# Four edits to a hybrid-attention layer on eight cores: rotary copies at the border, summed latent turns, the order of the end, and squares summed as two rounded halves

## The chip, the cores and the metric

The kernel runs on the eight cores of one Trainium2 chip. Each core computes 256 of the 2048 tokens (every eighth token), from inputs of its own, and no core exchanges anything with another. The metric is the device time in microseconds (us) of the slowest core; lower is better.

## What is computed

One layer with float32 inputs and a float32 result. `x` is 2048 tokens by 1024.

```python
h = _rmsnorm(x, g_mix)
p = h @ w_in      # fq, fk, fv (512 each), 8 gate logits, q latent 256, kv latent 128, rotary key 32
# group A, 8 heads x 64: causal softmax attention with the bias logcum[q] - logcum[k],
#   where logcum is the running sum of log_sigmoid(gate logit + b_f)
# group B, 8 heads: cq = _rmsnorm(q_lat, g_q) @ w_q_up;  ckv = _rmsnorm(kv_lat, g_kv) @ w_kv_up
#   rotary part of 32 beside 64 plain columns; mask by chunks of 64 tokens
x = x + concat(o_fox, o_mla) @ w_o
h2 = _rmsnorm(x, g_mlp)
x = x + square(relu(h2 @ w_ff1)) @ w_ff2
out = _rmsnorm(x, g_final)
```

`_rmsnorm` divides each token by the root of the mean of its squares plus 1e-6 and multiplies by a gain.

## The kernel before

The program has four stages, written as functions. Each hands a block of instructions to every engine, and each engine runs its own list in order; they meet only at semaphores. The order of the work is thus written out by hand, engine by engine, and an instruction that waits holds everything behind it on its engine.

**Precision.** A float32 product is made of rounded operands (type fp32r): each matrix is split into a rounded high half (ScalarE, ACT) and the rest (VectorE, DVE), and `product` issues three matmuls (hi·hi, hi·lo, lo·hi) at L237. A matmul of plain float32 operands shows in the trace as two instructions.

**`project`, to about 268 us.** Every core projects all 2048 tokens' keys, values and latents, in blocks of 256 tokens (n = 1 to 8), and its own 256 tokens' queries first (n = 0). TensorE (PE) goes through a block as: `lm_part` (latent, rotary key and gate columns, 48 matmuls), `sums(n)`, `k_part` (96 matmuls), two `v_part`, `latent_sums(n)`. In block 2 `sums(2)`, `latent_sums(1)` and the sum for the query latent stand after the first half of the keys. In the last block `latent_sums(8)` stands after the first half of the keys.
- The squares of x: ACT squares (L384), GpSimd (POOL) adds them up in `add_squares` (L339): three additions of 512 columns into `lanes`, then one of 256 into `total`. `sums(n)` multiplies `total` by a matrix of ones in plain float32 (L740), which sums over the partitions. This runs one block ahead of the PE.
- The latent's squares: DVE `read_latent` (L571) writes `lat_raw`, ACT `latent_square` (L417) squares it, `latent_sums` multiplies by ones (L740).
- DVE per block: `low` (L509, four for the block after), `variance` (L539) and `inverse` (L547 to L550), `read_latent`, `rotary_key` (L584 to L588), `read_keys` (L597), `gate_sums` (L644 to L650), and `variance`, `inverse` and `norm_latent` (L627 to L630) for the latent.
- POOL also makes the low halves of the keys (`low_keys`, L360).

**The border, 268 to 291 us.** `fox` takes over while the last value block is projected. PE: the last `v_part` with six chunks of head 0's maximum (L1290) between its parts, `absorb_heads` (L1380), `row` (L1304), `absorb_heads` again, then `scores(0)` and `scores(1)` (L1343, L1345). ACT's list there is: the last values (L252), `rotary_high(0)` (two copies, L1152), `high_absorbed(0)` and `(1)` (L1140), `exponentials(0)` and `(1)` (L1136), `repeat_keys(1)` (L1112). DVE's list is `low_absorbed(0)`, `(1)` (L1196), `mask_scores(0)`, `(1)` (L1255). `scores(1)` needs `low_absorbed(0)`, since it writes the same bank. `scores(2)` needs `exponentials(0)`. POOL does `rotary_rest(0)` and a memset, then waits for `exponentials(3)` and prepares the other four heads (L1103, L1071, L1084, L1086); ACT's `turn_queries(1)` (L1146) needs the first of these.

**`fox`, group A's attention, to about 392 us.** For each head h, four units u: `scores`, DVE mask, ACT exponential, `weigh` (L1370). Between the four `weigh` of a unit stand the chunks of `beside[h, u]`: maxima for the next head (L1290), maxima for group B (`lat_max`, L1298 and L1299), rows of maxima, and one `lat_turn` in unit 2. Each chunk writes one of two banks, which DVE must read (L1209, L1214, L1223, L1243) before the next but one may be written. A `lat_turn` transposes four 128x128 tiles of the latent by four PE transposes (L1314): for even h the high half, which DVE copies out (L1243), for odd h the low half, which DVE adds (L1241). Eight turns make four groups of four tiles of `latt`.

**`latent`, to about 465 us,** is group B's attention. **`finish`** is the output projection and the feed-forward part. Its end: the last three hidden tiles A, B, C are multiplied in twelve parts of three matmuls (L1985) in the order of `LAST_PARTS`; DVE adds each finished quarter to x2 (`add_last`, L1946), ACT squares it with a sum (L1841), DVE makes the variance (L1951, L1954), ACT a first guess of its inverse root (L1845, L1847), DVE one Newton step (L1960 to L1963). DVE scales the first half (L1968) and ACT the second (L1852), which POOL has multiplied by the gain before (L1860). SyncE (SP) issues four stores (L1773), in order.

```python
    LAST_PARTS = [(A, 0, 0), (A, 0, 1), (B, 0, 0), (B, 0, 1), (A, 1, 0), (B, 1, 0),
                  (C, 0, 0), (C, 0, 1), (C, 1, 0), (A, 1, 1), (B, 1, 1), (C, 1, 1)]
```

## Time and profile before

| what | value |
|---|---|
| times of three runs | 686.34, 687.54, 703.56 us (median 687.54) |
| the profiled execution, slowest core | 686.26 us |
| its span, from the first to the last instruction | 684.3 us (core 7; the others 681.3 to 684.2) |
| busy of the span: PE, DVE, ACT, POOL | 658.7, 474.3, 319.2, 96.7 us |
| mean granted TensorE clock of core 7 | 0.986 of full speed |

The span is one execution by the hardware profiler; 2.0 us of the execution's own time lie around it. Busy time is a sum of instructions, and matmuls overlap in it, so PE's share says that it seldom stands still, not how fast it is. Line numbers (L237) are of the kernel; a helper's line stands for all its callers. "issue" in a chain is time in which nothing that the profile shows was waited for. Names of tiles are the program's, and a tile is often used for several things: `p_sums_home` holds lanes, total, variances and later exponentials, `k_work_raw` holds x, exponentials and at the end x2.

### The profile page before, as it was taken

Reading aid. Unit: us, or ns where it says so; the run is one execution under the profiler, and the core shown is the slowest. Engines: PE = TensorE matmul, PEld = TensorE weight load, DVE = VectorE, ACT = ScalarE, POOL = GpSimd, SP = SyncE. Lnnn points to the kernel's source line nnn. Section 1 sums busy time; section 2 is a strip of 40 time slices with the busy share of each in tenths; the row PEclk is TensorE's granted clock in tenths of the full one; section 3 lists DMA queues with packets and bytes.
Section 4 is the critical chain, followed back from the end, with each engine's and each line's share of the span. In section 5 each row is a group of like instructions: output and inputs, shape, how many; then the busy total and the mean of one; then the engine's idle time right before and its main releaser. Section 6 shows DMA issues by size and latency. Waiting matters only on the chain.

```text
span 684.3 us, 10670 instructions; the slowest of 8 cores (681.3 to 684.3 us)
## 1 busy us (share of the span) xinstructions
PE 658.7 (96%) x4102; PEld 574.8 (84%) x4102; DVE 474.3 (69%) x854; ACT 319.2 (47%) x519; POOL 96.7 (14%) x73
## 2 busy tenths in 40 slices
PE   4989999999999999899999999999999999999995
PEld 4979998989999898688888867668799999999994
DVE  5569887759576685588888787769665555555544
ACT  5656544445343463553443244433556444444443
POOL 1225322313323105230000011000000000000001
PEclk9999999999999999899999999999999999999998
DMA  7984453432533419455454041102557555565521
GB/s 202 249 236 118 107 117 99 104 89 72 111 105 76 121 41 173 117 128 123 95 119 100 1 153 62 63 0 96 181 158 242 186 185 185 185 185 185 185 93 61
DMA packets 71090, 87.35 MB, mean 128 GB/s; under 512 B 37240, under 2 KB 55608, under 8 KB 70392
## 3 DMA queue, kind: packets, MB, share of 16 engines
q1 hardware_dynamic: 71041, 86.68, 46.1%
q8 instruction: 32, 0.52, 0.3%
q14 instruction: 17, 0.14, 0.1%
HBM read 72.90 MB, written 13.80 MB: 127 GB/s over the span
## 4 chain that ended last, share of the span: by engine, by line
PE 87%; DVE 6%; DMA 3%; ACT 2%; issue 0%; SPq 0%; DVEq 0%; ACTq 0%
PE psum L237 32%; PE psum L1985 29%; PE psum L1645 5%; PE psum L1659 5%; PE psum L1370 4%; PE psum L1298 2%; DMA p_raw_rest<-w_kv 2%; PE psum L1343 2%; PE psum L1345 2%; PE psum L1290 2%; PE psum L1299 2%; PE psum L740 1%; PE psum L735 1%; DMA k_work_raw<-x_own_t 1%; DVE f_part_max L1209 1%; DVE p_steps L1214 1%
## 5 line engine op out<-in xcount | busy, mean ns | idle before, releaser
L237 PE MATMUL psum<-k_work_hi,p_wk_hi 128*128 128x256 f32 (+1 forms) x384 | 111.1, 289 | 2.4 <-DVE p_wk_lo L521 2.4
L237 PE MATMUL psum<-k_work_hi,p_wk_lo 128*128 128x256 f32 (+1 forms) x384 | 108.1, 282 | 0.0
L237 PE MATMUL psum<-k_work_lo,p_wk_hi 128*128 128x256 f32 (+1 forms) x384 | 107.8, 281 | 0.0
L1869 DVE TENSOR_TENSOR c_w_lo<-k_w_raw,c_w_hi 128x1024 fp32r<-128x1024 f32 x48 | 58.5, 1222 | 31.5 <-ACT c_w_hi L1784 31.5
L237 PEld LDWEIGHTS psum<-k_work_hi,p_wk_hi 128*128 128x128 f32 (+1 forms) x384 | 69.7, 182 | 4.4 <-DVE p_wk_lo L521 3.8
L237 PEld LDWEIGHTS psum<-k_work_lo,p_wk_hi 128*128 128x128 f32 (+1 forms) x384 | 69.6, 181 | 0.6
L237 PEld LDWEIGHTS psum<-k_work_hi,p_wk_lo 128*128 128x128 f32 (+1 forms) x384 | 69.6, 181 | 0.0
L237 PE MATMUL psum<-k_value_hi,k_work_hi 128*128 128x512 f32 x128 | 51.4, 402 | 0.0
L1985 PE MATMUL psum<-k_work_hi,c_w_hi 128*128 128x256 f32 x176 | 50.1, 284 | 0.5 <-DVE k_work_lo L1874 0.5
L237 PE MATMUL psum<-k_value_hi,k_work_lo 128*128 128x512 f32 x128 | 50.5, 395 | 0.0
L1784 ACT ACTIVATE c_w_hi<-k_w_raw 128x1024 fp32r<-128x1024 f32 x48 | 49.1, 1048 | 2.1 <-DVE k_work_raw L1578 1.1
L1985 PE MATMUL psum<-k_work_lo,c_w_hi 128*128 128x256 f32 x176 | 50.0, 284 | 0.0
L1985 PE MATMUL psum<-k_work_hi,c_w_lo 128*128 128x256 f32 x176 | 49.9, 284 | 0.0
L509 DVE TENSOR_TENSOR k_work_lo<-k_work_raw,k_work_hi 128x512 fp32r<-128x512 f32 x36 | 43.6, 1254 | 3.0 <-ACT k_work_hi L380 2.7
L1796 ACT ACTIVATE c_relu<-psum 128x256 f32<-128x256 f32 x32 | 12.2, 383 | 66.9 <-PE psum L1985 66.9
L1530 ACT ACTIVATE m_e_full<-psum 128x512 f32<-128x512 f32 (+5 forms) x48 | 21.6, 485 | 40.8 <-PE psum L1645 25.9
L1860 POOL TENSOR_TENSOR k_q_raw<-k_work_raw,k_latt 128x512 f32<-128x512 f32 x2 | 2.6, 1280 | 256.0 <-DVE k_work_raw L1946 256.0
L1578 DVE TENSOR_TENSOR k_work_raw<-k_work_raw,m_e_full 128x512 f32<-128x512 f32 (+5 forms) x48 | 27.6, 602 | 15.1 <-ACT m_e_full L1530 14.7
L1869 DVE TENSOR_TENSOR k_w_first_lo<-k_w_raw,k_w_first_hi 128x1024 fp32r<-128x1024 f32 x22 | 26.8, 1222 | 14.9 <-ACT k_w_first_hi L1784 14.9
L1659 PE MATMUL psum<-m_e_full,k_latt 128*128 128x512 f32 (+5 forms) x96 | 36.7, 494 | 0.1
L1645 PE MATMUL psum<-k_value_hi,k_lat_hi 128*128 128x512 f32 (+5 forms) x96 | 36.0, 457 | 0.0
L1136 ACT ACTIVATE k_work_raw<-psum 128x1024 f32<-128x1024 f32 (+1 forms) x16 | 14.6, 919 | 45.7 <-DVE psum L1255 45.7
(265 smaller groups left out, 1829.2 us busy)
## 6 DMA issues: line engine op xcount, KB each, us to landing
k_w_raw<-w_ff SPq DMA_DIRECT2D x64, 512.0 KB, 4.5
k_work_raw<-x_t SPq DMA_DIRECT2D x32, 256.0 KB, 4.0
feat<-k_latt SPq DMA_DIRECT2D x32, 256.0 KB, 4.2
v_dram<-p_raw_rest SPq DMA_DIRECT2D x16, 256.0 KB, 3.8
k_w_raw<-w_o SPq DMA_DIRECT2D x8, 512.0 KB, 5.3
p_raw_rest<-w_kv SPq DMA_DIRECT2D x5, 612.0 KB, 6.5
p_wk_hi<-feat SPq DMA_DIRECT2D x4, 512.0 KB
p_wk_lo<-feat SPq DMA_DIRECT2D x4, 512.0 KB, 6.3
```

Of the source, the lines that this page charges most:

```text
L237: op = nc.tensor.matmul(out, w[i], a[j], start=start and k == 0, stop=stop and k == 2, skip_group_check=shared)
L509: nc.vector.tensor_tensor(act_lo[:, n % 2, cols(q, XC), :], x_sb[:, q, :, :], hi, ALU.subtract).then_inc(x_ready, 1)
L1136: nc.scalar.activation(e_full[i % E_SLOTS][:, :, seen], src, ACT.Exp).then_inc(exped, 1)
L1290: last = nc.tensor.matmul(out, of_head(qa_all, h)[0:ROWS, cols(t, P)], keys_hi[h % 2][0:ROWS, c, :], start=True, stop=True)
L1370: last = nc.tensor.matmul(o_ps[0:HD + ONES, s, lo:OWN], value_tile(s, j), e_full[i % E_SLOTS][:, b, lo:], start=j == 0, stop=j == KT - 1)
L1530: last = nc.scalar.activation(e_full[:, i % SLOTS, bank, used], s_ps[:, (i + 1) % 2, bank, used], ACT.Exp)
L1578: last = nc.vector.tensor_tensor(total, total, part, ALU.add)
L1645: last = nc.tensor.matmul(out, w, a, start=k == 0, stop=k == 3 and not masked)
L1659: last = nc.tensor.matmul(out, turned[:, j, :], heads(e_full[:, i % SLOTS, bank, 0:GROUP * (P - lo)]), start=j == 0, stop=j == (t + 1) * P ...
L1784: nc.scalar.activation(w_hi[i % RING], raw[:, i % RAW, :], ACT.Copy).then_inc(w_high, 1)
L1869: nc.vector.tensor_tensor(w_lo[i % RING], raw[:, i % RAW, :], w_hi[i % RING].bitcast(F32), ALU.subtract).then_inc(w_ready, 1)
L1985: op = nc.tensor.matmul(out, w[i], a[j], start=start and k == 0, stop=stop and k == 2)
```

## The change

- **Rotary copies.** `rotary_high(0)` moves behind `exponentials(1)` on ACT. DVE does `low_absorbed(i)` and `mask_scores(i)` alternately. DVE's wait for the stored keys goes.
- **Latent turns.** POOL adds high and low halves of the latent into `latt` (four additions of 128x512) after its `rotary_rest(0)` and ahead of its work for the other four heads; it waits for `abs_ready` and for the stored keys. Only odd heads turn, four tiles each, from `latt` in place, and DVE only copies. Four of eight turns go.
- **The end.** C's first two parts move ahead of the parts (A, 1, 0) and (B, 1, 0). POOL's gain products go to DVE (`gain_second`). ACT's list alternates between the two row tiles, and ACT issues the stores of the second halves itself.
- **Squares as two rounded halves.** POOL adds `total`, then the same sum again into a rounded half, then subtracts for the second half (three operations of 256 columns in the place of one). It waits for `sums(n-1)` ahead of the second, as these halves have one buffer. ACT squares the latent twice, once rounded; DVE subtracts (`low_square`, behind `rotary_key`). Both sums are then two rounded matmuls in the place of one plain one. The query latent's sum stays plain.

```diff
             pool.wait_ge(summed, first + QTR - 1)
-            if n >= 2:
-
-                pool.wait_ge(sums_done, n - 1)
-            add(total[:, n % 2, :], lanes[:, 0, :], lanes[:, 1, :]).then_inc(summed, 1)
+            add(total[:, n % 2, :], lanes[:, 0, :], lanes[:, 1, :])
+            if n >= 1:
+                pool.wait_ge(sums_done, n)
+            add(total_halves[:, 0, :], lanes[:, 0, :], lanes[:, 1, :]).then_inc(total_step, 1)
+            pool.wait_ge(total_step, n + 1)
+            nc.gpsimd.tensor_tensor(total_halves[:, 1, :], total[:, n % 2, :], total_halves[:, 0, :].bitcast(F32),
+                                    ALU.subtract).then_inc(summed, 1)
...
             act.wait_ge(lat_in, n)
-            if n > 2:
-                act.wait_ge(lat_sums_done, n - 2)
+            if n > 1:
+                act.wait_ge(lat_sums_done, n - 1)
+            nc.scalar.activation(lat_sq_halves[:, 0, :], lat_raw[:, n % 2, :], ACT.Square)
...
+        def low_square(n):
+            dve.wait_ge(lat_squared, n)
+            nc.vector.tensor_tensor(lat_sq_halves[:, 1, :], lat_sq[:, n % 2, :], lat_sq_halves[:, 0, :].bitcast(F32),
+                                    ALU.subtract).then_inc(lat_sq_split, 1)
...
+        def rounded_over_partitions(out, halves):
+            nc.tensor.matmul(out, ones[:, :].bitcast(F32R), halves[:, 0, :], start=True, stop=False)
+            return nc.tensor.matmul(out, ones[:, :].bitcast(F32R), halves[:, 1, :], start=False, stop=True)
...
-            over_partitions(out, [total[:, n % 2, :]]).then_inc(sums_done, 1)
+            rounded_over_partitions(out, total_halves).then_inc(sums_done, 1)
...
-            pe.wait_ge(lat_squared, n)
+            pe.wait_ge(lat_sq_split, n)
...
+        pool.wait_ge(abs_ready, 2)
+        for b in range(2):
+            pool.wait_ge(p.k_stored[b], 32 * LAST)
+        for part in range(KT // 4):
+            nc.gpsimd.tensor_tensor(keep["latt"][:, cols(part, 4), :].rearrange("p t c -> p (t c)"),
+                                    lat_hi[:, cols(part, HALF)].bitcast(F32), lat_lo[:, cols(part, HALF)].bitcast(F32),
+                                    ALU.add).then_inc(lat_whole, 1)
...
+        for g in range(2):
+            high_absorbed(g)
+        exponentials(0)
+        exponentials(1)
         act.wait_ge(p.rope_added, 4)
         rotary_high(0)
-        for g in range(2):
-            high_absorbed(g)
-        for i in range(2):
-            exponentials(i)
         repeat_keys(1)
...
-        for g in range(2):
-            low_absorbed(g)
         for i in range(2):
+            low_absorbed(i)
             mask_scores(i)
...
-    LAST_PARTS = [(A, 0, 0), (A, 0, 1), (B, 0, 0), (B, 0, 1), (A, 1, 0), (B, 1, 0),
-                  (C, 0, 0), (C, 0, 1), (C, 1, 0), (A, 1, 1), (B, 1, 1), (C, 1, 1)]
+    LAST_PARTS = [(A, 0, 0), (A, 0, 1), (B, 0, 0), (B, 0, 1), (C, 0, 0), (C, 0, 1),
+                  (A, 1, 0), (B, 1, 0), (C, 1, 0), (A, 1, 1), (B, 1, 1), (C, 1, 1)]
...
+            act.wait_ge(act_scaled, t + 1)
+            act.dma_start(out[cols(t, P), cols(1, HALF)], x2[:, t, cols(1, HALF)]).then_inc(act_stored, 16)
+
+        for half in range(2):
+            final_square(0, half)
+        first_guess(0)
+        final_square(1, 0)
+        scale_second(0)
+        final_square(1, 1)
+        first_guess(1)
+        scale_second(1)
...
-        add_last(0)
+        add_last(0, 0)
+        add_last(0, 1)
+        gain_second(0)
         last_variance(0)
-        add_last(1)
+        add_last(1, 0)
         last_inverse(0)
+        scale_last(0)
+        add_last(1, 1)
+        gain_second(1)
         last_variance(1)
-        scale_last(0)
         last_inverse(1)
         scale_last(1)
```

## Rows read from the trace of the kernel before

**Rows 1.** The page: the chain that ended last, by engine.
```profile
PE 87%; DVE 6%; DMA 3%; ACT 2%; issue 0%; SPq 0%; DVEq 0%; ACTq 0%
```
**Rows 2.** Busy time by stretch: PE, PEld, DVE, ACT, POOL, then clock, DMA share, GB/s.
```profile
50.80:264.40 213.60, 213.60 (x1437) 196.72 (x1436) 163.81 (x314) 102.51 (x179) 63.97 (x48) 1.00 0.41 99
...
283.20:289.90 6.70, 6.70 (x21) 5.00 (x21) 4.30 (x11) 2.44 (x3) 0.00 (x0) 0.50 0.16 34
```
**Rows 3.** Chain that ended last, in the projection: start, us, what.
```profile
73.34 1.73 PE psum L740 x8
...
121.43 5.63 PE psum L237 x48
127.06 0.43 PE psum L740 x2
```
**Rows 4.** Timeline of one projection block on POOL and DVE: start, us, engine, line.
```profile
160.18 1.08 POOL L339 TENSOR_TENSOR p_sums_home<-p_sums_home 128x256 f32<-128x256 f32 x1
...
167.66 0.42 DVE L588 TENSOR_TENSOR k_krs<-p_steps,k_krs 32x256 fp32r<-32x256 f32 x1
...
179.66 0.42 DVE L539 TENSOR_SCALAR p_sums_home<-psum 128x256 f32<-128x256 f32 x1 [6.35 <-PE psum L740]
```
**Rows 5.** The last block: DVE's timeline, then PE in the chain.
```profile
248.13 0.41 DVE L588 TENSOR_TENSOR k_krs<-p_steps,k_krs 32x256 fp32r<-32x256 f32 x1
...
249.43 0.43 PE psum L740 x2
```
**Rows 6.** Chain that ended last, across the border.
```profile
274.88 0.69 ACT p_raw_rest L252
275.59 1.06 ACT k_qr L1152
...
277.74 1.03 ACT k_value_hi L1140
278.80 2.35 DVE k_value_hi L1196 x2
...
281.52 1.03 ACT k_work_raw L1136
```
**Rows 7.** PE's timeline at the border: its two pauses, in brackets.
```profile
280.07 0.36 PE L1343 MATMUL psum<-p_wk_hi 67*128 67x192 f32 x1 [1.14 <-DVE k_value_hi L1196]
...
282.60 0.36 PE L1343 MATMUL psum<-p_wk_hi 67*128 67x192 f32 x1 [1.38 <-ACT k_work_raw L1136]
```
**Rows 8.** POOL and DVE side by side; ACT's next need of POOL.
```profile
296.55 2.36 POOL L1086 TENSOR_TENSOR k_qr<-k_q_raw,k_qr 32x1024 fp32r<-32x1024 f32 x1
...
296.62 0.69 DVE L1214 CUSTOM_DVE_ANT_0 p_steps<-psum,p_trig 128x512 f32<-128x512 f32 x1
...
299.63 1.06 ACT L1146 ACTIVATE p_wk_lo<-p_wk_hi 64x1024 fp32r<-64x1024 f32 x1
```
**Rows 9.** The chain at a turn of head 0, and PE's row behind it.
```profile
297.73 0.69 DVE k_latt L1243
...
380.65 0.45 PE psum L1314 x4
```
**Rows 10.** The end: PE's last parts and DVE's last addition in the chain, timeline rows.
```profile
667.85 4.93 PE psum L1985 x21
...
675.68 1.38 DVE k_work_raw L1946 x2
...
677.14 1.26 POOL L1860 TENSOR_TENSOR k_q_raw<-k_work_raw,k_latt 128x512 f32<-128x512 f32 x1 [1.47 <-DVE k_work_raw L1946]
677.15 1.26 DVE L1961 TENSOR_TENSOR c_small<-c_small 128x1 f32<-128x1 f32 x1
...
680.40 0.75 DVE L1968 SCALAR_TENSOR_TENSOR k_work_raw<-k_work_raw,c_small,k_latt 128x512 f32<-128x512 f32 x1
```
**Rows 11.** The four stores: ns min/median/max of the issue, and to landing.
```profile
L1773 SPq DMA_DIRECT2D out<-k_work_raw x4: 333/370/447, 679.7 to 681.6; - x4
...
DMA to landing us min/median/max: 2.1/2.2/2.4
```

More of the change, by code:

```diff
@@ L949, in fox @@
             beside[h, 1] += lat_max[:3]
-            beside[h, 2] += lat_max[3:] + [("lat_turn", h, 0)]
+            beside[h, 2] += lat_max[3:] + [("lat_turn", h // 2, 0)] * (h % 2 == 1)
         else:
@@ L953, in fox @@
             beside[h, 1] += lat_max[3:]
-            beside[h, 2] += [("lat_turn", h, 0)]
+            beside[h, 2] += [("lat_turn", h // 2, 0)]
         if h + 2 < HEADS:
@@ L1770, in _ @@
         for t in range(TT):
-            for half, done in ((0, scaled), (1, act_scaled)):
-                sp.wait_ge(done, t + 1)
-                sp.dma_start(out[cols(t, P), cols(half, HALF)], x2[:, t, cols(half, HALF)]).then_inc(stored, 16)
-        sp.wait_ge(stored, 16 * TT * 2)
+            sp.wait_ge(scaled, t + 1)
+            sp.dma_start(out[cols(t, P), cols(0, HALF)], x2[:, t, cols(0, HALF)]).then_inc(stored, 16)
+        sp.wait_ge(stored, 16 * TT)
+        sp.wait_ge(act_stored, 16 * TT)
     @block.scalar
@@ L1835, in _, with final_square, first_guess @@
         assert done == len(stream)
-        for t in range(TT):
-            for half in range(2):
-                act.wait_ge(final_in, 2 * t + half + 1)
-                if t or half:
-                    act.wait_ge(summed, TT + 2 * t + half)
-                nc.scalar.activation(junk[:, cols(half, HALF)], x2[:, t, cols(half, HALF)], ACT.Square,
-                                     accum_out=half_sums[:, t, half:half + 1]).then_inc(summed, 1)
+        def final_square(t, half):
+            act.wait_ge(final_in, 2 * t + half + 1)
+            if t or half:
+                act.wait_ge(summed, TT + 2 * t + half)
+            nc.scalar.activation(junk[:, cols(half, HALF)], x2[:, t, cols(half, HALF)], ACT.Square,
+                                 accum_out=half_sums[:, t, half:half + 1]).then_inc(summed, 1)
+        def first_guess(t):
             act.wait_ge(dev_in, t + 1)
@@ L1847, in _, with scale_second @@
             nc.scalar.activation(guess, guess, ACT.Exp, scale=-0.5).then_inc(guess_done, 1)
-        for t in range(TT):
+        def scale_second(t):
             act.wait_ge(gained, t + 1)
@@ L1941, in _, with add_last, gain_second @@
             done = min(done + 2, len(stream))
-        def add_last(t):
-            for half in range(2):
-                dve.wait_ge(y_done, 2 * t + half + 1)
-                part = x2[:, t, cols(half, HALF)]
-                nc.vector.scalar_tensor_tensor(part, y_ps[:, t, half, :], small[:, FACTOR, t:t + 1], part, ALU.mult,
-                                               ALU.add).then_inc(final_in, 1)
+        def add_last(t, half):
+            dve.wait_ge(y_done, 2 * t + half + 1)
+            part = x2[:, t, cols(half, HALF)]
+            nc.vector.scalar_tensor_tensor(part, y_ps[:, t, half, :], small[:, FACTOR, t:t + 1], part, ALU.mult,
+                                           ALU.add).then_inc(final_in, 1)
+        def gain_second(t):
+            dve.wait_ge(final_in, 2 * t + 2)
+            nc.vector.tensor_tensor(x_own[:, t, cols(1, HALF)], x2[:, t, cols(1, HALF)], last_gain[:, cols(1, HALF)],
+                                    ALU.mult).then_inc(gained, 1)
         def last_variance(t):
```

37 lines of the change are left out of this document (14 added, 23 removed).

## The prediction

> **What bounds the kernel now.** I read the page first, then the stages, the chain of waits, and the timelines of the places that the diff touches. PE is busy for 658.7 of 684.3 us and the chain that ended last runs over it for 87% [rows 1]. So an edit pays where it takes instructions from PE or shortens a place where PE stands; work taken from another engine pays nothing by itself. The reader is to see four places.
>
> In the projection, from 50.8 to 264.4 us, PE never pauses: 213.60 busy of 213.60, while DVE has 49.8 us left and POOL 149.6 [rows 2]. The sums over partitions stand in its chain at 0.43 us each, next to rounded matmuls of the same 256 columns [rows 3].
>
> At the border PE waits for a chain over ACT and DVE: values, rotary copies, absorbed copies, subtractions, exponential [rows 6]. It ends with pauses of 1.14 and 1.38 us, the last before 282.60 [rows 7], and a little later, from 283.2 to 289.9 us, the granted clock is 0.50, the lower of the two levels [rows 2].
>
> In group A's attention PE and DVE run head to head, DVE reading what PE writes [rows 9]. At the end, PE's last matmul ends about 676.3 and the span at 684.3; between them lies a chain over DVE and ACT and the stores [rows 10, 11].
>
> **Part 1, squares as two rounded halves.** A plain sum is 0.43 us on PE. 48 rounded matmuls take 5.63 us, so one takes 0.117 and the two halves 0.235 [rows 3]: 0.195 less for each sum. There are nine sums of x and eight of the latent. `sums(0)` runs before 42.9 us, while weights are still awaited, and gives nothing. `sums(1)` is in the chain at 50.4 us; of the four sums at 73.34 (1.73 us for eight instructions) two change, the query latent's two parts do not; then six of x and seven of the latent. That is 1 + 2 + 6 + 7 = 16, and 16 x 0.195 = 3.1 us off the path.
>
> What it adds lies beside PE. POOL gets two operations of 256 columns a block, 1.08 each by the row of the one there [rows 4], 2.2 us a block, of which POOL is busy less than a third [rows 2]. In the block shown, `total` is ready at 161.3; with the halves at 163.5, and `sums` needs it a block later, at about 185. The new wait of POOL is for the sum before, which in this block is done at about 156.4, so it holds nothing; in block 3 POOL comes at about 72.3 and the sum before stands at 73.34, so it waits some 1.3 us, with only `low_keys(2)` behind it, which starts at 84. DVE gets 0.42 us a block, the price of a subtraction of 256 columns, behind L588 at 168.1. ACT has squared the latent long before, as it starts when `lat_raw` lands, four DVE operations earlier; its second square is another 0.42. `latent_sums` of that block stands at about 179.2 [rows 4]. So 11 us are left in a middle block. The last block is the tight one: L588 ends at 248.54, the new subtraction at 249.0, and PE arrives at 249.43 [rows 5]. PE and DVE both hang on the sum before, DVE's path gets 0.45 longer and PE's does not: 0.4 us of room. I count no wait, and give 0.5 us for what the start and this place may lose; bounds 0 and 4 (a pause of 1 us there and a low clock behind it, as at the border).
>
> POOL and DVE share something: at 677.15 a DVE operation on one column takes 1.26 us, just as long as the POOL addition that began 0.01 before it [rows 10]. But at 296.62 DVE reads PSUM for 0.69 us, as long as ever, in the middle of a POOL subtraction of 2.36 [rows 8]. So two more POOL operations hold at most two DVE operations on SBUF, about 1 us each: 2.2 us a block beside the 0.42, for seven blocks 18 us, where DVE has 49.8 left [rows 2]. The Trainium skill ("SBUF — State Buffer", section "Who interferes with whom") has the pair of ports as a lock held for the whole instruction, against a DVE operation with both inputs in SBUF or in a two-port mode. It speaks against this change, which puts eighteen more POOL operations and eight more such DVE operations into one stage; by that rule, nothing more than the delays just counted. If the lock held for every DVE operation, it would be the third rival below; rows 8 speak for the narrow form.
>
> **Part 2, the rotary copies.** Before, ACT goes on from 275.57 with two copies of 1.06, and the first absorbed copy starts at 277.74 [rows 6]. The first absorbed bank is done on PE at about 276.15. So after the change `high_absorbed(0)` runs 276.2 to 277.2, and `(1)`, whose bank is done at 277.7, to 278.8. DVE subtracts the first at 277.3 to 278.5 (half of 2.35 [rows 6]), masks `scores(0)` at 279.0 to 279.4, subtracts the second to 280.6 and masks `scores(1)` to 281.1. `exponentials(0)` can start at 279.45 and take 1.03: `scores(2)` starts at 280.55 where it started at 282.60 [rows 7], 2.05 us earlier. What hides the copies now: they run at 281.9 to 284.0 and `repeat_keys` to 285.9; `lat_max(0)` needs the first at about 287 and `exponentials(2)` is late only for a PE beyond 289.
>
> The pause before `scores(2)` falls from 1.38 to about 0.6, and the one before `scores(1)` goes almost wholly. Before the clock fell PE had stood for 2.5 of some 4 us; now it would stand for 0.6. I take it that the clock holds. The stretch from 283.2 to 289.9 is one of six maxima, where DVE needs 0.75 each and a mask, 4.9 us, so not PE's half but DVE sets the other bound: 6.5 us instead of 8.1 from `scores(2)` to the next row of maxima, 1.5 more. Sum 3.5 us; bounds 2.0 (the clock falls as before) and 4.3.
>
> **Part 3, latent turns.** Four turns go. On PE each is 0.45, on DVE 0.69 [rows 9] and about 0.05 to the next. Behind the turn PE waits 0.2 us for DVE, so both lists matter here: the gain is between 0.45 and 0.74 a turn, and I take 0.5, nearer to PE's row: 2.0 us, bounds 1.7 and 3.0. The four that stay cost what they did, as DVE's addition is as long as its copy. POOL's four additions, 1.26 each for this size [rows 10], run from about 280.7 to 286; its next work waits for `exponentials(3)` at about 288 anyway, and ACT needs it only at 299.6 [rows 8]. So they cost nothing; they would from some 10 us of delay on.
>
> **Part 4, the end.** The last twelve parts take 0.70 us each and start at 667.85 [rows 10]. C's hidden tile is ready at about 669.65, and C's first part now comes at 670.66: no wait on PE. Row tile 0 is whole at 672.1 instead of 673.5, its variance, root and scaling run between the parts, and DVE is free at about 676.6, 0.25 after the last part lands. `add_last(1,1)` to 677.3, the gain product beside ACT's square to 678.05, variance 678.45, guess 678.95, step 679.75, scaling 680.55. Before, the held L1961 and the first tile's steps stood in this chain, and its scaling began at 680.40 [rows 10] and ended at 681.15: 0.6 less. The last of four stores in SP's list was issued at 681.6 [rows 11]; with the two of a tile from two engines the last leaves one issue (0.37) earlier. Sum 0.95; bounds 0.3 (a first store from ACT is slow, and it stands ahead of a square) and 1.6.
>
> **The sum.** 3.1 + 3.5 + 2.0 + 0.95 - 0.5 = 9.05 us. The profiled execution took 686.26, its span 684.3: the new one would be 677.2, with a span of 675.2. The runs shown have a median 1.3 above it, and the nearer two lie at 686.3 and 687.5, so I add 0.7: about **678.0 us**. Own range by the bounds: 675 to 682.
>
> **The rivals.**
> - *The border's clock falls as before* (for it: a pause of 0.6 us and the plain matmuls of `absorb_heads` stay; against: the pauses shrink to a quarter). Part 2 gives 2.0 instead of 3.5: 679.5.
> - *The rounded sums don't pay* (the last block's `latent_sums` waits for DVE behind `rotary_key`, PE pauses 0.5 to 1 and runs at 1.2 GHz for some 6 us, losing 3; or a pair costs as much as a plain sum). For it: only 0.4 us of room. Against: both lists start from the same sum. 3.1 to 4 us less: 681.5.
> - *POOL and DVE exclude each other for every operation* (slower). The place is the border: four additions of 1.26 stand against the six maxima, which DVE sets. DVE loses 5.0, part 2's 1.5 from the clock goes, and a second stretch at the lower clock loses 3.3: 9.8 against a gain of 9.05, so 687.5 or somewhat above. It decides from 9 us on. Against it: [rows 8].
> - *DVE was the bound of every turn*, and the end gives all: 3.0 and 1.6 in the place of 2.0 and 0.95: 676.3.
>
> **How the numbers follow.** Forecast 0.55, border's clock 0.22, sums don't pay 0.12, exclusion 0.04, more from turns and end 0.07. The range that holds 8 in 10 takes the first two whole and most of the third and the last: 674.0 to 683.0. Over 2% faster would be below 673.8, which no case reaches and which only a sum of upper bounds (3.1 + 4.3 + 3.0 + 1.6 = 12) comes near: 0.06. Over 2% slower is above 701: 0.02. The rest, 0.92, is within 2%, about what a measurement of this kernel can tell from no change; forecast and rivals all but lie there.
>
> **What the profile after would show.** L740's nine and eight pairs gone, and in the chain 0.23 us between blocks where 0.43 stood; PE still without a pause from 50 to 264, and the end of the projection 3 us earlier. `scores(2)` 5 us earlier than 282.60 by the clock of the span, and the granted clock of the next 7 us at 1.0. Four turns of 0.69 on DVE and periods of the even heads 0.5 shorter. From PE's last matmul to the end of the span 7.0 instead of 8.0 us. Wrong would be: a pause of PE ahead of a rounded sum, with DVE or POOL as its releaser; a clock of 0.50 after 280; ACT waiting for POOL at `turn_queries(1)`; DVE operations on PSUM held as long as a POOL addition.

## The result, and the profile after

The changed kernel takes 0.9893 of the time before (95% interval 0.9855 to 0.9931). Its profiled execution took 680.45 us with a span of 678.6, where the forecast of 678.0 for the whole had 677.2 and 675.2 for them, and the one before had 686.26 and 684.3. On another chip, beside its own runs of before (median 687.46), it took 677.75 us in the median of 4 and the ratio was 0.9874 (0.9852 to 0.9895). By the first ratio, 686.94 before becomes 679.6 us. (In two of the first four runs the cores of one die show a lower clock and the run takes 693 to 695 us; the ratios leave such runs out.)

The time of the kernel is that of the slowest of eight cores, and the cores differ by 7 us now. So I cut each core's trace at six matmuls that every kernel here has, and compare piece by piece. The table is worked out from the traces (starts of matmuls, mean of the eight cores): the first latent sum of squares; the first matmul of `absorb_heads`; the first `lat_max` matmul; the first matmul of the latent stage; the first of the last stage; the last one; the end of the span.

```
                     start   projection  border  group A  latent   last    end    mean
                     to sum  to absorb   to max  att.     stage    stage          span
before               73.31   201.40      16.05   101.51   101.79   180.30  8.70   683.06
after                73.59   198.80      12.09   100.34   101.84   180.55  7.47   674.67
difference           +0.28   -2.60       -3.96   -1.17    +0.05    +0.25   -1.23  -8.39
```

The projection's 201.40 and 198.80 are the same on all eight cores to 0.05. The start's are not: 72.5 to 74.2 before, 70.9 to 76.4 after. The last stage takes 180.0 us, or 181.5 on cores whose granted clock falls once near 490 us: two cores before, three after, one in the second profile of the changed kernel. The slowest cores of the two profiles are core 7 of before (684.3: start 73.6, last stage 181.5) and core 2 of the changed kernel (678.6: start 76.4, last stage 181.4), so the spans differ by 5.7 us and not by 8.4: the late start takes 2.8 of it back.

The page of the changed kernel, its chain by engine, for [rows 1]:

```profile
PE 85%; DVE 6%; DMA 5%; ACT 2%; issue 1%; POOL 1%; SPq 0%; DVEq 0%; ACTq 0%
```

Busy time of core 2 by stretch (PE, PEld, DVE, ACT, POOL, clock, DMA share, GB/s), the same stretches as [rows 2]:

```profile
53.20:264.40 211.20, 211.20 (x1428) 195.01 (x1428) 168.05 (x321) 104.40 (x187) 76.77 (x62) 0.99 0.36 99
...
283.20:289.90 6.70, 6.52 (x37) 5.22 (x38) 5.99 (x16) 3.68 (x4) 4.70 (x5) 1.00 0.44 99
```

PE is busy without a pause in the first, as before. In the second PE did 37 matmuls where the kernel before did 21, at a granted clock of 1.00 (2.4 GHz) where it was 0.50. POOL works there for 4.70 of 6.70 us and DVE for 5.99: they run side by side.

Core 2's chain that ended last, in the projection (start, us, what), for [rows 3]:

```profile
48.53 0.74 POOL p_sums_home L341
49.27 1.14 POOL p_total_halves L341
50.41 0.07 issue
50.48 1.27 POOL p_total_halves L360
51.76 0.04 issue
51.80 0.38 PE psum L759
...
76.49 0.12 PE psum L760
76.61 0.12 PE psum L759
76.73 0.12 PE psum L760
76.85 0.86 PE psum L755 x4
...
123.27 0.12 PE psum L759
123.39 0.12 PE psum L760
```

A rounded pair takes 0.24 us where 0.43 stood (0.12 and 0.12; L755 is the query latent's sum, left plain). But at 51.80 a sum stands in the chain behind three POOL operations, a wait that the prediction had not counted.

The last block's DVE and chain, for [rows 5]:

```profile
248.55 0.41 DVE L600 TENSOR_TENSOR k_krs<-p_steps,k_krs 32x256 fp32r<-32x256 f32 x1
249.00 0.43 DVE L591 TENSOR_TENSOR p_lat_sq_halves<-p_lat_sq,p_lat_sq_halves 128x256 fp32r<-128x256 f32 x1
...
249.85 0.12 PE psum L759
```

The subtraction ends at 249.43 and PE arrives at 249.85: the 0.4 us of room is there, and PE does not wait.

The border on core 2: ACT, DVE and POOL from their timelines, then PE's two pauses, for [rows 6] and [rows 7]:

```profile
278.06 1.03 ACT L1167 ACTIVATE k_value_hi<-psum 128x1024 fp32r<-128x1024 f32 x1 [0.62 <-PE psum L1396]
279.68 1.02 ACT L1163 ACTIVATE k_work_raw<-psum 128x1024 f32<-128x1024 f32 x1 [0.59 <-DVE psum L1275]
...
281.98 2.12 ACT L1179 ACTIVATE k_qr<-k_q_raw 32x1024 fp32r<-32x1024 f32 x2
```

```profile
279.21 0.43 DVE L1275 TENSOR_TENSOR psum<-psum,k_fox_mask 128x256 f32<-128x256 f32 x1 [0.48 <-PE psum L1361]
279.55 1.21 DVE L1223 TENSOR_TENSOR k_value_hi<-psum,k_value_hi 128x1024 fp32r<-128x1024 f32 x1
...
283.62 0.69 DVE L1241 CUSTOM_DVE_ANT_0 p_steps<-psum,p_raw_rest 128x512 f32<-128x512 f32 x1
...
284.26 0.69 DVE L1241 CUSTOM_DVE_ANT_0 p_steps<-psum,p_raw_rest 128x512 f32<-128x512 f32 x1
...
284.90 0.69 DVE L1241 CUSTOM_DVE_ANT_0 p_steps<-psum,p_raw_rest 128x512 f32<-128x512 f32 x1
```

```profile
280.85 4.99 POOL L1124 TENSOR_TENSOR k_latt<-k_lat_hi,k_lat_lo 128x512 f32<-128x512 f32 x4 [1.56 <-DVE k_value_hi L1223]
```

```profile
280.75 0.36 PE L1359 MATMUL psum<-p_wk_hi 67*128 67x192 f32 x1 [0.71 <-ACT k_work_raw L1163]
283.08 0.50 PE L1307 MATMUL psum<-k_work_hi,p_wk_hi 67*128 67x512 f32 x1 [0.26 <-DVE f_part_max L1236]
```

ACT goes from the absorbed copy to the exponential with 0.59 us between, and the rotary copies (x2, 2.12) stand behind, at 281.98. That is 5.41 us behind the row's transposes (276.57); the prediction's 281.9 lies 5.56 behind the row of the kernel before (276.34). The pause of 1.14 us before `scores(1)` is gone, the one of 1.38 before `scores(2)` is 0.71, and a small one of 0.26 stands before the third maximum. POOL's four additions take 1.25 each from 280.85 on, and DVE's reads of PSUM beside them are 0.69, as long as ever, one every 0.64.

The end on core 2, ACT and its queue, then the stores (issue in ns min/median/max), for [rows 10, 11]:

```profile
673.67 0.20 ACT L1864 ACTIVATE c_small<-c_small 128x1 f32<-128x1 f32 x1
674.74 0.72 ACT L1870 ACTIVATE k_work_raw<-k_q_raw,c_small 128x512 f32<-128x512 f32 x1 [0.86 <-DVE c_small L1988]
675.49 0.36 ACTq L1873 DMA_DIRECT2D out<-k_work_raw  x1
```

```profile
L1788 SPq DMA_DIRECT2D out<-k_work_raw x2: 343/343/343, 671.7 to 675.5; - x2
L1873 ACTq DMA_DIRECT2D out<-k_work_raw x2: 357/367/377, 671.8 to 675.5; - x2
```

The last two stores are issued together at 675.5, from two queues, 3.1 us ahead of the end of the span; before, the last of four was issued at 681.6, 2.7 us ahead of it. The second scaling of ACT, which starts at 674.74 here, stood on core 7 of the kernel before at:

```profile
680.46 0.72 ACT L1852 ACTIVATE k_work_raw<-k_q_raw,c_small 128x512 f32<-128x512 f32 x1 [0.32 <-DVE c_small L1963]
```

### The profile page after: what moved, and what is told of

Read it like the earlier page. It is cut to its first block, busy times and chain, and to the rows that moved or that the text cites. A ratio compares the mean times of both kernels' runs of the same rounds, so it can differ in the third digit from the quotient of the medians.

```text
span 678.6 us, 10679 instructions; the slowest of 8 cores (671.4 to 678.6 us)
## 1 busy us (share of the span) xinstructions
PE 652.2 (96%) x4086; PEld 568.9 (84%) x4086; DVE 479.0 (71%) x861; ACT 321.5 (47%) x527; POOL 117.6 (17%) x93
## 4 chain that ended last, share of the span: by engine, by line
PE 85%; DVE 6%; DMA 5%; ACT 2%; issue 1%; POOL 1%; SPq 0%; DVEq 0%; ACTq 0%
PE psum L239 31%; PE psum L2014 28%; PE psum L1661 5%; PE psum L1675 5%; PE psum L1386 4%; PE psum L1315 2%; PE psum L1359 2%; PE psum L1361 2%; DMA p_raw_rest<-w_q 2%; PE psum L1316 2%; PE psum L1307 1%; DMA k_work_raw<-x_t 1%; DMA k_latt<-w_kv 1%; DVE f_part_max L1236 1%; PE psum L750 1%
## 5 line engine op out<-in xcount | busy, mean ns | idle before, releaser
L239 PE MATMUL psum<-k_work_hi,p_wk_hi 128*128 128x256 f32 (+1 forms) x384 | 108.8, 283 | 2.0 <-DVE p_wk_lo L528 1.9
L414 ACT ACTIVATE p_sums_home<-p_sums_home 128x256 f32<-128x256 f32 x18 | 7.5, 414 | 58.5 <-DVE p_sums_home L546 58.5
```

Source lines behind the costliest of these rows:

```text
L239: op = nc.tensor.matmul(out, w[i], a[j], start=start and k == 0, stop=stop and k == 2, skip_group_check=shared)
```

## The experiments

Each is the changed kernel with one thing taken back, unless it says otherwise. The numbers are those of the table above, and kernels are compared piece by piece. On the chip of four of them (x sums plain, old turns, old VectorE order, old border) the granted clock fell in the projection and the last stage of most cores (means of 0.955 to 0.980), so of those runs I use the other pieces, which repeat to 0.1 us on all but three cores (group A, 1.0 to 1.5 us more, in the two kernels with VectorE's old order). Of the whole times only that of part 1 alone has an interval clear of the changed kernel's 0.9855 to 0.9931; what the other kernels show, their pieces show.

### Part 1: the sums

**Both sorts plain.**

```diff
-            rounded_over_partitions(out, total_halves).then_inc(sums_done, 1)
+            over_partitions(out, [total[:, n % 2, :]]).then_inc(sums_done, 1)
-            rounded_over_partitions(lat_sum_ps[:, 0, :], lat_sq_halves).then_inc(lat_sums_done, 1)
+            over_partitions(lat_sum_ps[:, 0, :], [lat_sq[:, n % 2, :]]).then_inc(lat_sums_done, 1)
```

(and the halves on POOL, ACT and DVE left out, with their waits)

> The changed kernel with every sum of squares plain again (part 1 undone, the other three parts kept). Theory: the rounded sums save 0.195 us each from block 2 on (15 of them, 2.9 us) but cost a new wait of 0.3 to 1.9 us ahead of the sum of block 1, so the time from the first latent sum to the absorbed queries grows by 2.9 us against the changed kernel, the time before it shrinks by about 1 us, and the whole is 1.5 to 2.5 us slower than the changed one: ratio to the kernel before 0.992 to 0.993. Rival, the sums gave the full 3.1 and the spread of the start is chance: 3 us slower, 0.994. Rival, the added work on POOL and DVE costs as much as it saves: same time as the changed one, 0.989.

Projection 201.40 on all cores, start 74.49, border 12.10, end 7.46. The rounded sums are worth 2.60 us there, where the theory had 2.9 from 15 sums: from the first latent sum on there are 14, six of x and eight of the latent, 0.186 each. The start did not come 1 us earlier but 0.9 later, within its scatter. Group A's attention is 99.97 instead of 100.34, which no theory had asked for (below). Whole: 0.9896 (0.9862 to 0.9931).

**Part 1 alone**, on the kernel before.

> The kernel before with part 1 alone: both sorts of sums as rounded halves, nothing else changed. Theory: from the first latent sum to the absorbed queries 198.8 instead of 201.4 us on every core where the granted clock stays near 1, with a border of 15 to 17.6 us and a fox stretch of 101.5 us as before; the first latent sum at 72 to 76 us, not later than before by more than 1 us in the mean. Whole: 2.6 us less than before, ratio 0.996. Rival: the wait of the input sums for GpSimd's halves at the start (0.3 to 1.9 us on six of eight cores of the changed kernel) eats it: mean of the first latent sum over 74.5 us and ratio 0.998 to 1.000.

Projection 198.80 on all cores, start 73.47, border 16.37, group A 101.55, end 8.57. Whole: 0.9975 (0.9958 to 0.9992), so 1.7 us of the 2.6 show in the slowest core; the interval, 0.5 to 2.9 us, takes both. The rival's start (over 74.5) did not come.

**The sums of x plain, the latent's rounded.**

```diff
-            rounded_over_partitions(out, total_halves).then_inc(sums_done, 1)
+            over_partitions(out, [total[:, n % 2, :]]).then_inc(sums_done, 1)
```

> The changed kernel, but the sums of squares of the inputs are plain float32 again: GpSimd makes one addition per block and no halves; the latent squares stay rounded halves. From the start of the first latent sum to the absorbed queries, the changed kernel took 198.8 us on all eight cores and the one with both sorts plain 201.4 us. Theory: each rounded sum pays the same 0.19 us, half of the 13 or 14 in that stretch are the inputs', so it becomes 200.0 to 200.2 us. Rival: the gain sits on one sort only (the other waits for its halves), then 198.8 or 201.4 us. Fox stage from the first matmul of a latent maximum to the latent stage: it was 100.34 us on every core with VectorE's latent subtraction in the program and 99.97 us on every core with neither sort rounded. If VectorE's own extra instructions in its stream make the 0.37 us, it stays 100.3 here; if GpSimd's do, it is 100.0. First latent sum: 70.9 to 76.4 us spread as in the changed kernel if the spread comes from the loads, tighter if it comes from GpSimd's three operations.

For the projection this says little: 202.7 and 203.0 us on the two cores with a mean clock of 0.98, where the kernel with old turns, rounded in both sorts, has 201.1 to 201.8 on cores of that clock in the same session. That is some 1.2 us more, as the theory had it, but with the clock in it. The rest is clean: group A 100.33.

**The first two sums of x plain**, so that POOL has one operation there and not three.

```diff
...
+            if n < 2:
+                add(total[:, n % 2, :], lanes[:, 0, :], lanes[:, 1, :]).then_inc(summed, 1)
+                return
...
```

> The changed kernel, but the sums of x of blocks 0 and 1 stay plain, so that POOL has one operation behind the lanes there and not three; from block 2 on all as in the changed kernel. Theory (the wait of PE for POOL ahead of the second sum is the loss of the start): that wait goes on all cores, and the time up to the first latent sum shrinks by about 1 us on average; whole about 1 us less than the changed kernel, ratio 0.987 to 0.988. Rival, the start is set by when the weights and x land: no difference, 0.989, and PE waits for DVE instead.

The wait is gone from all cores, and the start is 73.96, no earlier than the 73.59 with the wait: the rival came, not the theory. Whole: 0.9876 (0.9841 to 0.9911), projection 198.80. PE waits for DVE's low halves of the weights in its place: from 36 us to the first latent sum it waits 1.9 us in the mean of the changed kernel's cores, 0.9 of it for POOL, and 1.8 here, all of it for DVE. Core 0, PE's timeline:

```profile
43.94 0.39 PE L239 MATMUL psum<-k_work_hi,p_wk_hi 128*128 128x256 f32 x1 [1.11 <-DVE p_wk_lo L533]
47.23 0.39 PE L239 MATMUL psum<-k_work_hi,p_wk_hi 128*128 128x256 f32 x1 [0.20 <-DVE p_wk_lo L533]
50.93 0.39 PE L239 MATMUL psum<-k_work_hi,p_wk_hi 128*128 128x256 f32 x1 [0.15 <-DVE p_wk_lo L533]
```

Over all runs with POOL's halves in every block and a clean clock, the mean start is 73.6, 74.7, 73.7, 72.9, 73.5 and 73.7; without (before, both plain, the first two plain, and the tiny operations below) it is 73.3, 74.5, 74.0 and 73.3. Means 73.7 and 73.8: what the new wait costs is below what the start varies by.

### Part 2: the border

**ScalarE's old order**: the first rotary copy ahead of the absorbed copies.

```diff
+        act.wait_ge(p.rope_added, 4)
+        rotary_high(0)
         for g in range(2):
             high_absorbed(g)
         exponentials(0)
         exponentials(1)
-        act.wait_ge(p.rope_added, 4)
-        rotary_high(0)
```

> The changed kernel with the rotary copies of ACT ahead of the absorbed copies again; DVE's interleaving and all other parts are kept. Theory: PE's pauses ahead of the second and third scores come back, the clock falls to 0.50 behind them, and the time from the absorbed queries to the first latent maximum goes from 12.0 back to 15 to 16 us: ratio 0.994 to 0.995. Rival, DVE's new order gives a good part of it: 13.5 to 14.5 us with the clock at 1.0.

**VectorE's old order**: both subtractions ahead of both masks.

```diff
-        for i in range(2):
-            low_absorbed(i)
-            mask_scores(i)
+        for g in range(2):
+            low_absorbed(g)
+        for i in range(2):
+            mask_scores(i)
```

> The changed kernel with VectorE's old order at the border (both low halves of the absorbed queries, then both masks); ScalarE keeps the new order. From absorb_heads to the first latent maximum the changed kernel took 11.9 us with the clock at full speed, and the one with ScalarE's old order 12.8 us where the granted clock held (cores 0 and 2) and 13.9 or 15.3 where it was 0.83 or 0.66 in 280 to 290 us. Theory: VectorE's order is worth 0.8 to 1.2 us by itself and the clock falls on some cores, as it did there: 12.7 to 13.2 us where it holds, 1.1 to 2.4 us more where it does not. Rival (mine at the prediction): the gain belongs to moving the rotary copies, VectorE's order is worth nothing, 11.9 to 12.1 us on every core with the clock at full speed.

**Both old orders.**

> The changed kernel with both old orders at the border. Theory: this undoes all of the border's gain: 15.0 to 17.6 us, mean 16.0, granted clock 0.66 to 0.83 in 280 to 290 us on all cores, as in the kernel before; whole time 4 us above the changed kernel. Rival: another part of the change (GpSimd's latent sums, the stores that no longer are awaited at that place) made some of it; then the mean stays at 14 to 15 us.

PE's pauses at the border: core 0 with ScalarE's old order, core 6 with VectorE's, core 7 with both.

```profile
274.66 0.38 PE L1321 MATMUL psum<-k_ident,f_neg_max 128*1 128x128 f32 x2 [0.20 <-DVE f_neg_max L1250]
278.39 0.36 PE L1359 MATMUL psum<-p_wk_hi 67*128 67x192 f32 x1 [1.13 <-DVE k_value_hi L1223]
279.78 0.36 PE L1359 MATMUL psum<-p_wk_hi 67*128 67x192 f32 x1 [0.25 <-ACT k_work_raw L1163]
```

```profile
276.03 0.38 PE L1322 MATMUL psum<-k_ident,f_neg_max 128*1 128x128 f32 x2 [0.20 <-DVE f_neg_max L1250]
281.25 0.36 PE L1360 MATMUL psum<-p_wk_hi 67*128 67x192 f32 x1 [1.75 <-ACT k_work_raw L1163]
```

```profile
274.95 0.38 PE L1322 MATMUL psum<-k_ident,f_neg_max 128*1 128x128 f32 x2 [0.20 <-DVE f_neg_max L1250]
278.66 0.36 PE L1360 MATMUL psum<-p_wk_hi 67*128 67x192 f32 x1 [1.11 <-DVE k_value_hi L1223]
281.18 0.53 PE L1360 MATMUL psum<-p_wk_hi 67*128 67x192 f32 x1 [1.38 <-ACT k_work_raw L1163]
```

The first line of each is the row's transposes, the last the first matmul of `scores(2)`. Between them lie 5.12 us with ScalarE's old order, 5.22 with VectorE's, 6.23 with both, and 4.18 with neither (core 2 of the changed kernel, 276.57 to 280.75). Before it was 6.26 (core 7, 276.34 to 282.60). So each half is worth 1.0 to 1.1 us of pauses, and they add up to 2.08.

The rest of the border's 4 us is the granted clock of the stretch behind. Windows of 280 to 290 us, cores 0 and 4 of the kernel with ScalarE's old order:

```profile
280.00:290.00 10.00, 9.57 (x58) 7.69 (x58) 7.89 (x21) 3.59 (x4) 8.02 (x6) 1.00 0.53 117
```

```profile
280.00:290.00 10.00, 8.97 (x38) 7.19 (x38) 6.85 (x14) 4.66 (x5) 4.97 (x4) 0.66 0.29 60
```

Core 0 crosses the border in 12.9 us and core 4 in 15.3, with the same pauses ahead of it (1.13 and 0.25; 1.13 and 0.20). The table by kernel:

```
                    row to     border, us       cores with a fall of the
                    scores(2)  min, mean, max   clock at the border
both old (before)   6.3        15.0 16.1 17.6   8 of 8
both old (undone)   6.2        15.1 16.3 17.6   8 of 8
VectorE old         5.2        14.0 14.8 15.5   8 of 8
ScalarE old         5.1        12.8 14.1 15.3   6 of 8
changed             4.2        11.9 12.1 13.0   1 of 8 (again: 0 of 8)
```

With ScalarE's new order alone (the row "VectorE old") the rival, mine at the prediction, had 11.9 to 12.1 us and the clock at full speed; it takes 14.0 to 15.5. With ScalarE's old order the theory had 15 to 16, the rival 13.5 to 14.5 at a clock of 1.0; it takes 12.8 to 15.3, and the clock decides between them. The kernels "both old (undone)" and "VectorE old" ran on the chip with the lower clocks, but so did x sums plain and old turns, which have both new orders, and on their 16 cores the border takes 11.9 to 12.0 us: the fall comes with the pauses.

The new orders do not rule it out. In nine profiles with both (72 cores, the table's two among them) the clock fell at the border on 6 cores, and the border took 13.0 to 14.4 us there; with both old orders it fell on all of 24. Whole: 0.9922 (0.9895 to 0.9948), 0.9924 (0.9898 to 0.9950) and 0.9926 (0.9893 to 0.9959).

### Part 3: the turns

**Eight turns of halves**: POOL's additions left out, and DVE copies the high half and adds the low one, as before.

```diff
-            beside[h, 2] += lat_max[3:] + [("lat_turn", h // 2, 0)] * (h % 2 == 1)
+            beside[h, 2] += lat_max[3:] + [("lat_turn", h, 0)]
```

> The changed kernel with part 3 undone: eight turns of latent halves with VectorE's addition, no additions on GpSimd. Theory: four turns fewer are worth 4 x 0.29 us, so the stretch from the first latent maximum's matmul to the latent stage goes from 100.34 to 101.5 us on every core, and the border stays at 12.0 us, since GpSimd's four additions (6.8 us) lie beside other work. Rival: GpSimd's additions, which now stand beside VectorE's first maxima at the border, slow VectorE there; then the border falls below 11.9 us without them and part of the 1.2 us shows there. Whole: 1.2 us above the changed kernel, ratio to before 0.990 to 0.993.

Group A 101.55, border 11.95: as the theory says, and POOL's additions cost the border nothing. Whole: 0.9896 (0.9867 to 0.9925).

**One turn in the place of four.** The kernel leaves out the first three turns, so twelve of the sixteen tiles of `latt` are not turned and its result is not the layer's. It serves for the time alone. (PE also waits for POOL's sums once, ahead of its ninth unit.)

```diff
-            beside[h, 2] += lat_max[3:] + [("lat_turn", h // 2, 0)] * (h % 2 == 1)
+            beside[h, 2] += lat_max[3:]
```

> The changed kernel with only the last of its four turns of latent sums; the other three are left out, so that twelve tiles of the turned latents are not those of the reference. Eight turns took 101.5 us from the first latent maximum to the latent stage, four 100.34 us, or 99.97 us where VectorE's late mask of 0.35 us at one place (35.9 us into the stretch) is absent. Theory: a turn is worth 0.385 us and the late mask is a thing apart, so it becomes 98.8 us, or 99.2 us if the late mask stays. Rival: a turn is worth the 0.29 us of the plain difference, then 99.5 us. Second rival: VectorE's chain is full behind a removed turn and the three give less than 0.2 us each, then 99.8 us or more.

98.88 us, on every core 98.8 or 98.9. Against 99.97 that is 0.36 a turn, against the eight of before (101.51 - 98.88) / 7 = 0.376. The late mask below is not there.

**A tiny operation of DVE** in the place of each subtraction, sums plain.

```diff
-            nc.vector.tensor_tensor(lat_sq_halves[:, 1, :], lat_sq[:, n % 2, :], lat_sq_halves[:, 0, :].bitcast(F32),
-                                    ALU.subtract).then_inc(lat_sq_split, 1)
+            nc.vector.memset(lat_sq_halves[0:1, 1, 0:1].bitcast(F32), 0.0).then_inc(lat_sq_split, 1)
```

> The changed kernel with both sorts of sums plain, as in the run of that, but VectorE writes one element where it made the low half of the latent squares, once a block, so its stream of instructions has the changed kernel's length. The late mask (VectorE idle for 0.41 us behind its own latent maximum, all scores in, at 35.9 us into the fox stretch) was there on all cores of every kernel with VectorE's low halves and absent without. Theory: it hangs on the place in VectorE's stream, so the stretch is 100.3 us here. Rival: it hangs on the rounding of the sums or on buffers, then 99.97 us. From the first latent sum to the absorbed queries it is 201.4 us either way.

100.34 us, with a projection of 201.40. The mask 35 us into the stretch on core 0 of three kernels: changed, both sums plain, tiny operations.

```profile
316.46 0.43 DVE L1275 TENSOR_TENSOR psum<-psum,k_fox_mask 128x256 f32<-128x256 f32 x1 [0.42 <-DVE f_neg_lat L1250]
```

```profile
324.00 0.43 DVE L1267 TENSOR_TENSOR psum<-psum,k_fox_mask 128x256 f32<-128x256 f32 x1
```

```profile
320.84 0.43 DVE L1269 TENSOR_TENSOR psum<-psum,k_fox_mask 128x256 f32<-128x256 f32 x1 [0.41 <-DVE f_neg_lat L1244]
```

In the first and third DVE stands for 0.4 us behind its own last operation. No other engine releases it: PE's last matmul of those scores had begun 0.73 us before 316.46, where a mask elsewhere begins 0.3 to 0.4 behind it. PE then waits 0.53 for the reduction, where it waits 0.21 elsewhere. The third kernel has the changed one's number of instructions on DVE and none of its rounding. But the eight instructions are not enough by themselves: part 1 alone and the kernel with eight turns have them too, and their group A takes 101.55, as before.

### Part 4: the end

**The last stage's end as before**: the order of the parts, the gain products on POOL, ACT's and DVE's lists, and all four stores from SP.

> The changed kernel with the last stage as it was before (order of the last parts, gain products on POOL, all four stores from SP). Theory: from PE's last matmul's start to the end of the span 8.7 us instead of 7.5, so 1.2 us slower than the changed kernel, everything before it the same: ratio 0.991. Rival, the start and the border explain the whole gain: 7.5 us again.

End 8.60 instead of 7.47; whole 0.9879 (0.9841 to 0.9917). From PE's last matmul to the issue of the last store it is 5.68 us on every core, as before, and 4.30 on every core of the changed kernel; from there to the end of the span 2.9 (3.0 before) against 3.2. The edits of the end were undone together, so no run tells them apart. Core 7, DVE's timeline: the operation on one column that POOL's product holds, as in [rows 10], is back.

```profile
666.53 1.26 DVE L1977 TENSOR_TENSOR c_small<-c_small 128x1 f32<-128x1 f32 x1
```

### The changed kernel once more

> The changed kernel once more, beside the one before. Theory: each core's first latent sum falls anywhere in 71 to 77 us from one execution to the next, since it hangs on when the weights land and not on the change; the other stretches repeat: 198.8, 11.9 to 12.1, 100.34, 101.8, 180 or 181.5, 7.5 us where the granted clock is near 1. Ratio 0.987 to 0.990. Rival: a core keeps its own start (core 2 last at 76.4, core 0 first at 70.9), then the place on the chip sets it.

Start 73.74 (70.7 to 76.2), 198.80, 11.94, 100.33, 101.84, 180.14, 7.46; ratio 0.9874. Core 2 starts at 75.3, core 0 at 74.0, core 6 at 76.2 and core 3 at 70.7 (72.8 and 71.4 in the first profile): the order is partly another.

## Why the prediction was right, and where it was off

Term by term, with what the pieces show (the table of the result, mean of the cores):

```
                     forecast            measured
part 1, the sums     3.1 - 0.5 = 2.6     2.6 in the projection
part 2, the border   3.5                 4.0
part 3, the turns    2.0                 1.2
part 4, the end      0.95                1.2
sum                  9.05                9.0
start +0.3, last stages +0.3             -0.6
mean span            9.05                8.4
```

**Part 1** is right in its count and nearly in its price: the chain has 0.43 before and 0.24 after, 0.19 each. From the first latent sum on there are 14 sums, and they give 2.6 by the starts of matmuls, 0.186 each. The other two, `sums(1)` and `sums(2)`, lie ahead of it: from the one to the first latent sum no core takes less than 23.39 us with plain sums, nor less than 23.01 with part 1 alone, 0.38 for the two. So all sixteen give 3.0 for the forecast 3.1, and that 2.6 stands in both columns is luck: the forecast took 0.5 off for waits, the piece leaves out two sums. The step "I count no wait" failed, by a sign that the prediction had named, a pause ahead of a rounded sum with POOL as its releaser. `sums(1)` waits on six of eight cores, 0.3 to 1.9 us, since POOL has three operations there in a row and that sum is not a block later, as the later ones are. I had looked at the room in block 3 and after and at the last block, and not at the first. It cost nothing that can be seen: with the wait taken away PE waits for the weights' low halves, and the start is the same within its scatter. That leaves the two early sums' 0.38 unseen as well. Part 1 alone has the 2.60 on every core; its whole, 0.9975, takes the term in but does not size it.

**Part 2** came out by the mechanism given. `scores(2)` is 2.08 us earlier behind the row, forecast 2.05; the pause before it is 0.71, forecast 0.6; the clock holds on most cores, as forecast, and that is worth 1.9 and not 1.5. By the clock of the span `scores(2)` comes 4.4 us earlier in the mean (282.3 to 277.9) and not 5: 2.6 and 2.08, less the later start. The step that was off is "DVE needs 0.75 each", which gave 6.5 us from `scores(2)` to the next row of maxima: it is 6.03 (280.75 to 286.78 on core 2; before, 282.60 to 290.68 on core 7, 8.08), as DVE's maxima start 0.64 apart there. The rival in which the clock falls as before came on 6 of 72 cores with both new orders, on six of eight where only DVE's order is new and on all where only ACT's is. Nothing but these counts says how far the border is from it.

**Part 3** is the mis-sized term: "the gain is between 0.45 and 0.74 a turn, and I take 0.5". A turn is worth 0.36 to 0.385, below the lower bound. Its row on PE was read rightly: the four transposes start 0.44 us ahead of the next instruction (300.31 to 300.75 on core 0). But the mask that follows starts 0.35 us behind PE's last scores with a turn and 0.39 without (302.06 and 301.71 in the changed kernel, 304.80 and 304.41 with one turn, core 0), so 0.04 of PE's gain is lost again. That leaves 0.40; the last 0.02 to 0.04 no row here explains. 4 x 0.385 = 1.54. The other 0.37 of the difference to 1.17 is the late mask above. It takes both parts: the eight more instructions on DVE of part 1, and the four turns of part 3. With either undone it is not there.

**Part 4** gave 1.23 for 0.95, inside its bounds. Its two steps, by the rows of core 7 before and core 2 after: from PE's last matmul to ACT's last scaling it is 3.55 us instead of 4.59 (671.19 to 674.74, 675.87 to 680.46), 1.04 less where the forecast had 0.6; from there to the issue of the last store 0.75 instead of 1.09, 0.34 less, forecast 0.37. The forecast had no term for what follows, and there 0.2 is lost: from the issue of the last store to the end of the span it is 3.2 instead of 3.0 in the mean, and the stores take 2.5 to 2.9 us to land in pairs from two queues (core 2) where they took 2.1 to 2.4 from one (core 7 before). What each edit gives of the 1.04 is not shown.

**The rivals.** Exclusion of POOL and DVE for every operation is refuted: four additions lie beside the maxima, which keep their 0.69, and leaving the additions out changes the border by 0.1 at most. In the projection, DVE is busy for 168.05 us of 211.20 where it was 163.81 of 213.60, so 43 us are left where 50 were. Of the 18 us allowed for held operations and subtractions, some 4 came: on core 0 seven subtractions of 0.43, 3.0 us, and of the others mainly one operation of `inverse`, 0.63 in the mean (L555) where it took 0.49 (L548). The Trainium skill ("SBUF — State Buffer", section "Who interferes with whom") says that a VectorE instruction with two SBUF inputs contends with a GpSimd instruction that reads SBUF, and one with at most one SBUF input, outside the two-port modes, does not. The trace agrees: the column operation held for 1.26 us came back with the old end, and the reads of PSUM beside the four additions were not held. "The rounded sums don't pay" is refuted by the last block's room of 0.42 us and by 2.6 us on every core. That DVE was the bound of every turn, at 0.74 a turn, is refuted by the 0.36 to 0.385.

The total is nearer than its parts deserve, and that is luck: part 3's 0.8 too much and the 0.5 and 0.3 too little of parts 2 and 4 cancel. That 679.6 is 1.6 us above the forecast goes with the start, in so far as the profile shows it: the mean span fell by 8.4 us, and the slowest core had the latest start, 2.8 us behind the mean of the eight. In the second set of runs the median was 677.75.

## What to carry to other kernels

Where PE stands twice within a few microseconds, price the pause and the clock behind it apart: here 2.1 us of pauses went, and 1.9 us more because the clock then held, and with half of the edit it held on 2 of 16 cores. Look at the first round of a loop for itself when a helper engine's chain gets longer; the slack of the later rounds says nothing about it. Where two engines run head to head, removing a step from both can give less than the shorter of its two rows: here 0.36 to 0.385 us for 0.44 on PE and 0.69 on DVE. Read the last stores to their landing and not to their issue: of 0.34 us saved at the issue 0.2 were lost behind it. That the two stores hold each other up when they are issued together is not shown.

## What the runs showed that I had not expected

- Instructions of one stage changed the time of another: eight more on DVE in the projection, and one mask in group A's attention comes 0.35 us late on all eight cores, with its semaphores there. With the instructions replaced by ones that write one element, for which no engine waits, it stays. It is gone without them, with the four even heads' turns back, and with the first three turns left out (98.88 us), of which one stands ahead of the mask: there a single instruction less moves it. That it hangs on the place in DVE's stream of instructions fits all of these; what DVE does in those 0.4 us no trace here shows, and it stays open.
- The start of the same program varies by 5 us and more from core to core and from one execution to the next (70.7 to 78.3 us over the kernels outside the chip with the lower clocks), more than any single part of this change is worth. Whole times of two kernels that differ by 2.6 us in a piece that repeats to 0.05 us had overlapping intervals (0.9893 and 0.9896); the pieces told them apart in one profile each.
- A fall of the granted clock near 490 us is worth some 1.5 us, on none to three cores of eight, in kernels that are the same there.
